# A decoder layer on 8 cores: V loads placed between the blocks of P x, and all convolution taps on VectorE

### What is the reference?

```python
proj = x @ w_in                       # q1q2 | k1k2 | v | glu columns, x is (512, 2048)
attn = sum over keys of (softmax(q1 k1 + bias) - lam * softmax(q2 k2 + bias)) @ v   # 8 heads, causal
attn = rms_norm(attn, subln_g) * (1 - lambda_init)
h = a * sigmoid(gate)                 # a, gate: the glu columns
h = causal depthwise conv(h, 31 taps) + conv_b                 # 1024 channels
conv = silu(layer_norm(h, conv_ln_g, conv_ln_b))
x = layer_norm(alpha * x + concat([attn, conv]) @ w_out)
# PEER: q = x @ wq, top 16 product keys of each of 8 heads, e their experts, g the softmax of their scores
y = sum over 8 heads and 16 experts of g * gelu(x . u_table[e]) * v_table[e]
x = layer_norm(alpha * x + y)
```

### What does the change do?

The eight V loads, which followed all four X loads, are placed two behind the second X load, two behind the third and four behind the fourth, and alternate between the two column halves of V. Only two blocks of P x (8 of 16 tiles of `pxT`) are kept, and the room that this frees is two more slots, for V loads alone. The products with V accumulate in one PSUM bank, which is zeroed first by a matmul, instead of four. The residual rows, the last norm's rows and the first norm's rows are loaded behind the second, third and fourth block of P x; before, the last norm's rows came behind all units. VectorE does the taps of all four channel tiles at once, in another distribution over the units, and GpSimd none. VectorE takes over from ScalarE the copies of the last two heads' keys, and the mean and squares of the convolution's norm stand earlier in the order of ScalarE. The last part of the rows of x is loaded at the 21st GLU unit.

```diff
-CONV_DVE = 3
...
+VALUE_ROOMS = 2
 BLOCK_UNITS = KT // UK
 
 
-LOADS = ("KGGGGG" * 2 + "KGG" + "GQ" * 4 + "K" + "QQKQQKKK" + "O" * 5 + "XOXXX"
-         + "V" * 8 + "OO" + "A" * 8 + "W" * 16)
+LOADS = ("KGGGGG" * 2 + "KGG" + "GQ" * 4 + "K" + "QQKQQKKK" + "O" * 5 + "XOXVVXVVXVVVVOO" + "A" * 8 + "W" * 16)
 UNITS = len(LOADS) * LK // UK
+
+
+def value_part(n):
+
+    return n // 2 % 2, n // 4 * 2 + n % 2
...
-PV_BANKS = (6, 7, 0, 1)
+PX_KEPT = 8
+PV_BANK = 7
...
+LAST_REST = ("G", 20)
...
-           + [at("O", 0)] + [at("O", 3)] * 3 + [at("O", 7), at("V", KT - 1)])
+           + [at("O", 0)] + [at("O", 3)] * 3 + [at("O", 7), at("V", KT - 1)] + [at("K", 14)] * VALUE_ROOMS)
...
-        slots.append(min(range(ROOMS), key=lambda s: free[s]))
+        rooms = ROOMS + (VALUE_ROOMS if 2 * l + 1 <= at("V", KT - 1) else 0)
+        slots.append(min(range(rooms), key=lambda s: free[s]))
...
-    pxT, PX, PX_END = place("pxT", [P, KT, HEADS * OWN], F32, ACTT + KEY_SLOTS * SLOT_BYTES)
+    PX = ACTT + (KEY_SLOTS + VALUE_ROOMS) * SLOT_BYTES
+    pxT = place("pxT", [P, PX_KEPT, HEADS * OWN], F32, PX)[0]
...
+    x1T = place("x1T", [P, KT, OWN], F32, HI)[0]
+    x1 = place("x1", [P, D], F32, HI + 2 * UK * CB * 4)[0]
+    gb2, e_ = place("gb2", [P, 2, HALF], F32, HI + 4 * UK * CB * 4)[0::2]
+    assert e_ <= HI_END and wide_before(at("X", 2)) % HI_SLOTS == 2 and wide_before(at("X", 4)) % HI_SLOTS == 4
+    keysT = place("keysT", [P, 2 * PH, NK], F32, PX + SLOT_BYTES)[0]
+    LATER = ACTT + KEY_SLOTS * SLOT_BYTES
...
+            def load_rest(i):
+                if i < len(PARTS) - 1:
+                    load_x(i, x_rest, x_restT, rest_in)
+
             def load_window(u):
-                window_parts(u, lambda i: load_x(i, x_tail, x_tailT, tail_in),
-                             lambda i: load_x(i, x_rest, x_restT, rest_in))
+                window_parts(u, lambda i: load_x(i, x_tail, x_tailT, tail_in), load_rest)
+                if unit(u) == LAST_REST:
+                    load_x(len(PARTS) - 1, x_rest, x_restT, rest_in)
 
 
             for n in range(2):
@@ -443,9 +457,6 @@
             for l in range(1, UNITS // 2):
                 load_window(2 * l)
                 load(l)
-
-            sp.wait_ge(unit_used, UNITS)
-            sp.dma_start(gb2[:, :, :], gb_second).then_inc(gb2_in, 16)
...
-            def last_channels(i, t0, t1):
-
-                ct = 4 * i + CONV_DVE
-                pool.wait_ge(conv_in_ok, i + 1)
-                if i and t0 == 0:
-                    pool.wait_ge(pool_conv, 1)
-                y_ct = conv_y[:, ct, :]
-
-                def of_channel(n):
-                    return chan[:, ct, n:n + 1].broadcast_to([P, OWN])
-
-                for tap in range(t0, t1):
-                    product = conv_pr[tap % 3][:, CONV_DVE, :]
-                    taps.wait(1)
-                    taps(nc.gpsimd.tensor_tensor(product, conv_in[:, ct, tap:tap + OWN], of_channel(tap), ALU.mult))
-                    taps.wait()
-                    add = nc.gpsimd.tensor_tensor(y_ct, product, y_ct if tap else of_channel(TAPS), ALU.add)
-                    if tap < TAPS - 1:
-                        taps(add)
-                    else:
-                        add.then_inc(pool_conv, 1)
...
-            mask_bias(0)
-            mask_bias(1)
-            last_channels(0, 0, TAPS)
-            for n, h in enumerate(range(2, 5)):
-                last_channels(1, 6 * n, 6 * n + 6)
-                mask_bias(h)
-            last_channels(1, 18, TAPS)
-            for h in range(5, HEADS):
+            for h in range(HEADS):
...
+                if n >= PX_KEPT:
+                    act.wait_ge(unit_used, at("V", 4 * (b - 2) + 3) + 1)
+                nc.scalar.activation(pxT[:, n % PX_KEPT, :], psum[:, PX_BANKS[n % len(PX_BANKS)], :], ACT.Copy).then_inc(px_ok, 1)
...
+                act.wait_ge(unit_used, at("X", 3) + 1)
                 act.dma_start(x1[0:OWN, :], x_own).then_inc(own_in, 16)
 
+            def load_last_norm():
+
+                act.wait_ge(unit_used, at("X", 5) + 1)
+                act.dma_start(gb2[:, :, :], gb_second).then_inc(gb2_in, 16)
+
             def load_first_norm():
 
-                act.wait_ge(unit_used, at("V", 0))
+                act.wait_ge(unit_used, at("X", 7) + 1)
...
+            then("K", 15, conv_mean)
             then("K", 15, exps, 5)
+            then("K", 15, conv_squares)
             then("X", 1, keep_map, 4)
-            then("X", 1, conv_mean)
-            then("X", 1, conv_squares)
-            then("X", 1, keep_keys, 15, range(6, 8))
             then("X", 1, conv_deviation)
             then("X", 1, conv_swish)
             then("X", 1, keep_map, 5)
@@ -792,9 +778,12 @@
             then("X", 1, keep_map, 6)
             then("X", 1, keep_map, 7)
             for n in range(KT):
-                then("X", 5 if n < 4 else 7, keep_px, n)
-            then("V", 0, load_residual)
-            then("V", 0, load_first_norm)
+                then("X", min(n // 4 * 2 + 3, 7), keep_px, n)
+                if n == 7:
+                    then("X", 7, load_residual)
+                if n == 11:
+                    then("X", 7, load_last_norm)
+            then("X", 7, load_first_norm)
...
+                if b == 0 and r == 0:
+                    pe.wait_ge(alpha_ok, 1)
+                    for half in range(2):
+                        nc.tensor.matmul(psum[half * OWN:(half + 1) * OWN, PV_BANK, :], alpha_id[:, OWN:P], pad_s[0:OWN, :],
+                                         start=True, stop=False)
...
-                        last = nc.tensor.matmul(psum[c % 2 * OWN:(c % 2 + 1) * OWN, PV_BANKS[h // 2], 0:P],
-                                                pxT[:, kt, h * OWN:(h + 1) * OWN], w[:, kk, c * P:(c + 1) * P],
-                                                start=(kt == 0), stop=(kt == KT - 1))
+                        last = nc.tensor.matmul(psum[c % 2 * OWN:(c % 2 + 1) * OWN, PV_BANK, h // 2 * P:(h // 2 + 1) * P],
+                                                pxT[:, kt % PX_KEPT, h * OWN:(h + 1) * OWN], w[:, kk, c * P:(c + 1) * P],
+                                                start=False, stop=(kt == KT - 1 and h >= HEADS - 2))
...
-                pe.wait_ge(kT_ok, h + 1)
+                if h < 6:
+                    pe.wait_ge(kT_ok, h + 1)
+                else:
+                    pe.wait_ge(kT_late, h - 5)
...
+            then("K", 13, conv_sums, 0)
             then("K", 14, turn_maps, 4)
-            then("K", 14, conv_sums, 0)
+            then("K", 14, conv_sums, 1)
             then("K", 15, turn_maps, 5)
-            then("K", 15, conv_sums, 1)
...
-                half = slice(4 * i, 4 * i + CONV_DVE)
+                half = slice(4 * i, 4 * i + 4)
                 dve.wait_ge(conv_in_ok, i + 1)
 
                 def of_channel(n):
-                    return chan[:, half, n:n + 1].broadcast_to([P, CONV_DVE, OWN])
+                    return chan[:, half, n:n + 1].broadcast_to([P, 4, OWN])
 
                 def products(tap):
-                    return conv_pr[tap % 3][:, 0:CONV_DVE, :]
+                    return conv_pr[tap % 3][:, :, :]
...
+            def keep_late_keys():
+                dve.wait_ge(unit_used, at("K", 15) + 1)
+                for h in (6, 7):
+                    nc.vector.tensor_copy(kT[:, h, :], psum[:, K_BANKS[h % 4], :]).then_inc(kT_late, 1)
...
-            then("K", 7, conv_taps, 0, 16, 23)
-            then("K", 9, conv_taps, 0, 23, 31)
-            then("K", 9, glu_value, 1)
-            then("K", 9, query_blocks, 0)
-            then("K", 9, conv_taps, 1, 0, 2)
+            then("K", 7, conv_taps, 0, 16, 31)
+            then("K", 7, glu_value, 1)
+            then("K", 7, conv_taps, 1, 0, 4)
+            then("K", 7, query_blocks, 0)
+            then("K", 9, conv_taps, 1, 4, 7)
             then("K", 11, softmax_start, 0)
-            then("K", 11, conv_taps, 1, 2, 8)
+            then("K", 11, conv_taps, 1, 7, 12)
             then("K", 11, map_weights, 0)
             then("K", 11, softmax_start, 1)
-            then("K", 11, conv_taps, 1, 8, 14)
+            then("K", 11, conv_taps, 1, 12, 18)
             then("K", 13, query_blocks, 1)
             then("K", 13, map_weights, 1)
             then("K", 13, map_low, 0)
             then("K", 13, softmax_start, 2)
-            then("K", 13, conv_taps, 1, 14, 19)
+            then("K", 13, conv_taps, 1, 18, 23)
             then("K", 13, map_weights, 2)
             then("K", 13, map_low, 1)
             then("K", 13, softmax_start, 3)
-            then("K", 15, conv_taps, 1, 19, 24)
+            then("K", 15, conv_taps, 1, 23, 27)
             then("K", 15, map_weights, 3)
             then("K", 15, map_low, 2)
             then("K", 15, softmax_start, 4)
-            then("K", 15, conv_taps, 1, 24, 30)
+            then("K", 15, conv_taps, 1, 27, 31)
+            then("K", 15, conv_sum)
             then("K", 15, map_weights, 4)
```

(54 more changed lines are left out.)

### What does the profiler show before the change?

How to read it: one execution, slowest core, us unless ns; L and a number is a source line. 1 busy time by engine, 2 the same in 40 slices (tenths; PEclk the granted TensorE clock), 3 DMA queues, 4 the chain that set the end, 5 groups by cost and what they waited for, 6 DMA issues and landing times.

```text
span 741.6 us, 6068 instructions; the slowest of 8 cores (732.6 to 741.6 us)
## 1 busy us (share of the span) xinstructions
PE 542.6 (73%) x2174; PEld 269.9 (36%) x2174; DVE 372.9 (50%) x672; ACT 142.7 (19%) x252; POOL 205.1 (28%) x276
## 2 busy tenths in 40 slices
PE   7999979899799999985876545554555555455554
PEld 6677646578268863532221111111111111111112
DVE  3668883997440002454375753844444444444443
ACT  4566343422542111120101010100000000000001
POOL 1001960483000000126225253343333333323301
PEclk9999989999899988886675585557655575666577
DMA  8999897469697399999999999999999999999993
GB/s 246 328 330 309 265 342 239 118 213 287 230 315 271 129 283 342 341 346 340 323 344 342 342 341 325 343 340 341 345 330 333 344 342 333 336 336 343 342 329 131
DMA packets 33518, 225.44 MB, mean 304 GB/s; under 512 B 3912, under 2 KB 4936, under 8 KB 7120
## 3 DMA queue, kind: packets, MB, share of 16 engines
q0 software_dynamic: 18432, 134.23, 53.1%
q1 hardware_dynamic: 12912, 85.20, 34.7%
q10 hardware_dynamic: 2144, 5.62, 3.5%
HBM read 224.49 MB, written 0.54 MB: 303 GB/s over the span
## 4 chain that ended last, share of the span: by engine, by line
DMA 48%; PE 36%; DVE 6%; issue 6%; ACT 2%; POOL 1%; POOLq 0%; DVEq 0%; ACTq 0%
DMA raw<-peer_u,idx 40%; PE psum L881 7%; PE psum L845 7%; PE psum L907 6%; PE psum L858 5%; DMA raw<-weights 4%; DMA raw<-peer_v,idx 3%; PE psum L871 3%; PE psum L1003 2%; PE psum L925 2%; POOL raw L521 1%; DVE junk L1410 1%; PE psum L980 1%; PE psum L990 1%; DVE raw_low L1136 1%
## 5 line engine op out<-in xcount | busy, mean ns | idle before, releaser
L1105 PE MATMUL psum<-raw,spread 128*64 128x512 f32 x512 | 206.1, 952 | 158.3 <-DMA raw<-peer_v,idx 134.8
L1410 DVE SCALAR_TENSOR_TENSOR junk<-raw,x 128x2048 f32<-128x2048 f32 x64 | 146.7, 2292 | 177.5 <-DMA raw<-peer_u,idx 177.5
L1105 PEld LDWEIGHTS psum<-raw,spread 128*64 128x64 f32 x512 | 50.2, 193 | 313.4 <-DVE spread L1419 177.8
L521 POOL DMA_INDIRECT raw<-peer_u,idx x64 | 61.3, 957 | 252.1 <-DVE junk L1410 221.4
L1136 DVE TENSOR_TENSOR raw_low<-raw,hi 128x1024 fp32r<-128x1024 f32 x56 | 69.7, 1283 | 45.1 <-ACT hi L578 45.0
L822 ACT ACTIVATE gelu<-dots 128x1 f32<-128x1 f32 x64 | 12.6, 202 | 345.7 <-DVE junk L1410 345.7
L521 POOL DMA_INDIRECT raw<-peer_v,idx x64 | 70.5, 1101 | 19.5 <-issue 19.2
L578 ACT ACTIVATE hi<-raw 128x1024 fp32r<-128x1024 f32 x56 | 56.8, 1055 | 45.3 <-DMA raw<-weights 36.6
L845 PE MATMUL psum<-actT,hi 128*128 128x512 f32 x128 | 43.3, 421 | 8.7 <-DVE raw_low L1136 5.1
L858 PE MATMUL psum<-actT,hi 128*128 128x512 f32 x128 | 41.9, 409 | 0.3 <-DVE raw_low L1136 0.3
L871 PE MATMUL psum<-hi,actT 128*94 128x512 f32 x128 | 40.0, 393 | 1.0 <-DVE raw_low L1136 1.0
(11 more groups left out here) (180 smaller groups left out, 604.0 us busy)
## 6 DMA issues: line engine op xcount, KB each, us to landing
raw<-weights SPq DMA_DIRECT2D x71, 1024.0 KB, 14.4
raw<-x_loads SPq DMA_DIRECT2D x4, 1024.0 KB, 11.0
x_rest<-x_restT SPq DMA_DIRECT2D x3, 832.0 KB, 16.9
bias_t<-bias_rows ACTq DMA_DIRECT2D x16, 128.0 KB, 7.0
raw<-weights SPq DMA_DIRECT2D x2, 512.0 KB, 8.8
gb<-gb_first ACTq DMA_DIRECT2D x1, 1024.0 KB, 19.3
keysT<-keys_t ACTq DMA_DIRECT2D x1, 1024.0 KB, 10.8
raw<-peer_u,idx POOLq DMA_INDIRECT x64, 22.2
```

The source lines that it names most:

```text
L521: nc.gpsimd.indirect_dma_start(row_buffer(slots[s]), None, table[0], bass.IndirectOffsetOnAxis(idx[:, j:j + 1], 0)).then_inc(arrived[s], 16)
L1105: last = nc.tensor.matmul(psum[h * OWN:(h + 1) * OWN, ACC[b], :], spread[:, j % SPREADS, :], row_buffer(v_slots[j % len(v_slots)])[:, (2 * ...
L1410: nc.vector.scalar_tensor_tensor(junk[:, j % 2, :], row_buffer(u_slots[s]), 1.0, x1[:, :], ALU.mult, ALU.mult, accum_out=dots[:, j:j + 1]) ...
```

### What were the times without the change?

| | before |
|---|---|
| median of 3 runs | 743.79 us (743.36 to 768.36) |
| profiled execution: its time | 743.36 us |
| its span on the slowest core | 741.6 us |
| PE busy | 542.6 us (73%) |
| DVE busy | 372.9 us (50%) |
| ACT busy | 142.7 us (19%) |
| POOL busy | 205.1 us (28%) |
| HBM read | 224.49 MB, 303 GB/s over the span |
| DVE sums of taps, 128x192 (L1216) | 60, 25.7 us, mean 429 ns |
| POOL tap products and sums (L508, L510) | 62 and 60, 29.8 and 25.2 us |

### Did it help?

Run time went down by 2.9%.

| | before | after |
|---|---|---|
| median, us (4 runs each) | 745.89 (743.36 to 768.36) | 723.72 (722.26 to 750.73) |
| ratio, 95% interval | | 0.9707 [0.9662, 0.9752] |
| profiled execution: its time, its span | 743.36, 741.6 | 722.26, 720.5 |
| spans of the eight cores | 732.6 to 741.6 | 714.4 to 720.5 |
| HBM read over the span | 303 GB/s | 312 GB/s |

The account below looks back on a forecast made before the run. Transfers were taken to bind from about 260 us, TensorE before, with the first routed row a second limit. 15.4 us from the hole plus 1 to 2 from 180 to 200 us, less some 4, gave 13 us: 730.5 us, range 724 to 740.

Parts of the forecast that it names:

- What binds the kernel: From about 260 us on transfers bind (DMA share 0.99); bytes moved earlier are missing later from a stream without gap.
- The hole in 220 to 260 us: Before the transfer-bound stretch, 15.4 us of idle transfer time; the change fills it and most should reach the end.
- The convolution, sized at 1 to 2 us: In 180 to 200 us, earlier taps without GpSimd let the transfers, 0.72 busy there, follow: 1 to 2 us gained.
- The 4 us to be lost while only the first rows can be gathered: Around the start of the gathers, some 4 us subtracted from the gain, as only the first rows can be gathered.
- Routing 3 to 5 us earlier: First routed row, known at 320.18 us before, to gain 3 to 5 us from the earlier convolution taps.
- The taps on VectorE alone: In the convolution, the extra channel column costs VectorE less than the concurrent GpSimd work did; no size given.
- The way to the other side: Short V products between P x blocks lower TensorE's clock; routing and gathers 20 us later, 760 us; slower has chance 0.04.

### Why the time fell by 22 us and not by 13

The forecast was 730.5 us (724 to 740), a gain of 13 us, and "within 2%" had the greatest chance, 0.60. Measured were 723.72 us, 0.3 us under the low end of that range, and a gain of 22 us or 2.9%, over 2%. The direction and the limit were right, the sizes of the terms were not, and their errors partly cancelled.

**The main cause, outright.** The kernel before is bound by its transfers from about 255 us on, and DMA idled ahead of that because the slots were held by loads that TensorE had not used: in 180 to 260 us the queue of loads waited 42.6 us for the products of P x to release one. The change gives slots back sooner in two ways: the V products between the blocks of P x return slots inside that stretch, and the earlier convolution brings TensorE to all of it sooner. In 180 to 260 us the rate rose from 237 to 306 GB/s, 5.5 MB or 16.3 us at 338 GB/s, and the windows to 320 us sum to 20.4 of the 21.1 us between the two profiled spans. With only the loads, slots and P x changed and the convolution as before, the kernel was 13 us faster, with TensorE's gap in 180 to 200 us unchanged; with only the convolution changed it was 9 us faster. Making the first routed row 8 us later cost the kernel before nothing that could be measured (ratio 1.0002, interval 0.9965 to 1.0038).

**What binds the kernel: right.** The prediction said that transfers bind from about 260 us on and that bytes moved earlier are missing later from a gapless stream. Four more copies of 1 MB in the full stretch made the changed kernel 27 us slower, though the first routed row came at the same 300 to 303 us. The rate of that stretch, 338 GB/s with all cores streaming, is near what the Trainium skill, "HBM Reference", section "Specifications (TRN2)", gives as a core's share, about 358 GB/s; the trace is 6% below it.

**The hole in 220 to 260 us, of whose 15.4 us of idle transfer time most was to reach the end: too large by itself.** After the change 6 us of it are still idle (DMA share 0.99 and 0.71), and the added bytes there are 46 GB/s and 97 GB/s over 20 us each, 2.9 MB or 8.5 us. The loads part alone, which was to fill this hole, put only 1.2 MB (3.6 us) there and 2.4 MB (7.1 us) into 180 to 220 us; that it gained 13 us, as many as the forecast of the whole, is chance. The two added slots, left empty in an otherwise changed kernel, cost about 1 us (ratio 0.9726 against 0.9707); they mainly shift when the bytes come.

**The convolution, sized at 1 to 2 us: the step that failed most.** Alone it gave 9 us. The prediction priced only the idle DMA time in 180 to 200 us, and too low at that: a share of 0.72 is 5.6 us of idle time. Nor was that time the convolution's alone, as the loads part by itself brought 308 GB/s there against 224, with TensorE's gap unchanged. What the prediction left out is that the slots tie the loads to TensorE everywhere behind the gap. The late convolution cost TensorE 4.8 us of waiting, and the granted clock fell to 0.54 in 190 to 195 us, so that twelve products behind the gap took 5.32 us instead of 2.73; together some 7.4 us (an estimate from these rows). With the convolution part alone TensorE was busy 19.96 of those 20 us instead of 15.16, and the hole in 220 to 260 us was nearly as long (13.8 us) but began earlier, 6 us of idle time before 240 us instead of 3; the first index came 8.7 us earlier (median of the eight cores). When a hole moves forward, the full stretch behind it begins sooner with the same bytes in hand. A sum that prices a gap only where it lies misses this.

**The 4 us to be lost while only the first rows can be gathered: not there.** The changed kernel's DMA share in 300 to 320 us is 1.00, because W loads still come beside the first gathers until about 315 us. With the first routed row put 8 us later in the changed kernel they ended at about 312 us, the share fell to 0.40 in 310 to 315 us, and the kernel took 5 to 6 us more (2 to 10 by the intervals). The loss is real, but lies some 2 to 3 us beyond where the change ends.

**Routing 3 to 5 us earlier: the sign right, the size too small, and of little account for the kernel before.** The first index came 11 us earlier as a median over the eight cores (300.8 against 311.8 us). On the slowest cores it was 302.4 against 320.2 us, but there the kernel before had a granted clock of 0.82 in 260 to 320 us. In the profile of the kernel before, core 0 had it at 320.2 and core 5 at 312.4 us, and their spans are 741.6 and 740.8 us. Earlier routing was needed all the same, not to gain time but to let the gain pass: with it at 308 to 311 us the changed kernel already gives time back.

**The taps on VectorE alone: right.** The fourth channel column was to cost VectorE less than GpSimd's work beside it had. A sum of taps over 192 elements took 443 ns (median) while GpSimd did its taps and 352 ns when it did not; over 256 elements it takes 418 ns. The fourth column costs 66 ns and the company of GpSimd had cost 91 while it lasted. The Trainium skill, "GPSIMD Engine Reference", section "Key points", says that GpSimd shares its SBUF interfaces with VectorE and contends with instructions of two SBUF inputs; the trace agrees, with 443 against 352 ns.

**The way to the other side, 760 us by a lower granted clock under short V products: it did not come.** With V products between the blocks of P x the granted clock stayed at 1.00, the level of 2.4 GHz, in every 20 us from 180 to 260 us. Two cores of the kernel before that ran at 0.81 to 0.82 behind 260 us show what such a fall is worth there: some 8 us of routing and at most 1 us of the end. With the loads part alone two cores fell too, to 0.81 to 0.85 in 280 to 320 us. In 260 to 300 us every profiled execution with the old convolution (three) has such a pair of cores, and with the new one (five) every core stands at 1.00. That speaks for the convolution part, but no run shows how it would do that.

**What stays open.** The loads part was not taken apart fully. The two added slots are worth about 1 us by the ratios and at most 6 by the intervals. The order of the loads, the earlier residual and norm rows and the earlier last part of x were not run alone. The 0.84 MB more in 0 to 120 us (299 to 306 GB/s) appear with neither part alone (299 and 298 GB/s), and the 0.66 MB more in 260 to 320 us come at a DMA share of 1.00 before and after; neither is explained. Nor was it tried how far routing would have to slip in the kernel before until it costs time.

### What carries over to other kernels?

When a stream of transfers is full to the end, price a change by the bytes that it moves out of the full stretch and into idle time before it, and check separately how much slack the chain has that must start the next kind of transfer. Where slots tie loads to the progress of an engine, a gap of that engine costs the transfers later, when the slots are full, and not only where the gap lies. A delay put on purpose into one chain, in the kernel before and in the one after, shows which limit binds and how far the change has moved them together.

### What was not expected of the hardware?

Four copies of 1 MB from HBM to HBM, issued among the loads, cost the kernel 27 us, where 4.19 MB of loads take 12.4 us at 338 GB/s. Beside them the profile counted 230 GB/s of reads at a DMA share of 0.98, where loads into SBUF stand at 338 to 343.
